# A decoder step with forgetting attention: decode logits and their extreme in one instruction, probability copies ahead of Exp

**Profile.** The page is one execution under the profiler, slowest core; times in us unless marked ns, Lnnn a source line. Parts: engine busy times, 40 slices in busy tenths (PEclk is TensorE's granted clock), DMA queues, the critical chain, the costliest instruction groups (busy, mean ns, idle before and its releaser), DMA issues.

```text
span 2156.3 us, 44565 instructions
## 1 busy us (share of the span) xinstructions
PE 2084.2 (97%) x17411; PEld 2024.7 (94%) x17411; DVE 1591.8 (74%) x2492; ACT 1016.3 (47%) x1927; POOL 308.9 (14%) x491
## 2 busy tenths in 40 slices
PE   9999997888999989999999999998999999999999
PEld 7999996666899989999999999998999999999999
DVE  6766644564433598888888888899888888888876
ACT  5333323344523355555555555565545454545554
POOL 2310002444211051111111111110000000000000
PEclk9999999898999999999999999999999999999999
DMA  5323325764232324645454554576455555555554
GB/s 166 95 81 93 87 74 195 254 214 149 79 85 84 85 79 136 167 124 165 127 158 139 147 149 137 159 227 194 142 145 143 144 143 144 143 145 142 164 162 113
DMA packets 437179, 300.97 MB, mean 140 GB/s; under 512 B 17618, under 2 KB 407476, under 8 KB 437028
## 3 DMA queue, kind: packets, MB, share of 16 engines
q1 hardware_dynamic: 423812, 266.46, 43.9%
q0 software_dynamic: 13168, 32.53, 4.5%
q10 hardware_dynamic: 48, 0.02, 0.0%
HBM read 260.20 MB, written 38.73 MB: 139 GB/s over the span
## 4 chain that ended last, share of the span: by engine, by line
PE 88%; DVE 5%; issue 2%; DMA 2%; ACT 2%; SPq 1%; POOL 0%; ACTq 0%; DVEq 0%
PE ps L2425 10%; PE ps L2428 10%; PE ps L2427 10%; PE ps L2487 10%; PE ps L2489 10%; PE ps L2488 10%; PE ps L2097 7%; PE ps L2098 7%; PE ps L2101 7%; PE ps L2277 1%; PE ps L2303 1%; PE ps L2322 1%; DMA d_raw<-u_rows 1%; PE ps L2341 1%; PE ps L2289 1%
## 5 line engine op out<-in xcount | busy, mean ns | idle before, releaser
L2487 PE MATMUL ps<-d_fac,w_hi 128*128 128x272 f32 x1792 | 523.4, 292 | 10.0 <-DVE w_lo L1911 4.5
L2489 PE MATMUL ps<-d_fac,w_lo 128*128 128x272 f32 x1792 | 518.0, 289 | 0.0
L2488 PE MATMUL ps<-d_fac,w_hi 128*128 128x272 f32 x1792 | 516.5, 288 | 0.0
L2487 PEld LDWEIGHTS ps<-d_fac,w_hi 128*128 128x128 f32 x1792 | 337.2, 188 | 16.0 <-issue 12.6
L2097 PE MATMUL ps<-act_lo,w_hi 128*128 128x272 f32 x1280 | 350.1, 291 | 1.9 <-DVE act_lo L1661 1.9
L2098 PE MATMUL ps<-act_hi,w_hi 128*128 128x272 f32 x1280 | 346.7, 289 | 0.0
L2488 PEld LDWEIGHTS ps<-d_fac,w_hi 128*128 128x128 f32 x1792 | 337.6, 188 | 0.0
L2489 PEld LDWEIGHTS ps<-d_fac,w_lo 128*128 128x128 f32 x1792 | 337.0, 188 | 0.0
L2101 PE MATMUL ps<-act_hi,w_lo 128*128 128x272 f32 x1280 | 266.4, 289 | 0.0
L2097 PEld LDWEIGHTS ps<-act_lo,w_hi 128*128 128x128 f32 x1280 | 242.1, 189 | 5.4 <-issue 3.8
L2098 PEld LDWEIGHTS ps<-act_hi,w_hi 128*128 128x128 f32 x1280 | 242.0, 189 | 0.0
(11 more groups left out here) (296 smaller groups left out, 4407.3 us busy)
## 6 DMA issues: line engine op xcount, KB each, us to landing
w_raw<-in_w_up SPq DMA_DIRECT2D x128, 512.0 KB, 6.4
w_raw<-in_w_down SPq DMA_DIRECT2D x100, 512.0 KB, 5.0
w_raw<-in_w_qkv SPq DMA_DIRECT2D x48, 512.0 KB, 3.8
u_rows<-t_buf POOLq DMA_DIRECT2D x128, 136.0 KB, 2.1
d_raw<-u_rows SPq DMA_DIRECT2D x31, 544.0 KB, 4.1
v_page<-in_cache_v SPq DMA_DIRECT2D x64, 256.0 KB, 5.2
w_raw<-in_w_o SPq DMA_DIRECT2D x32, 512.0 KB, 3.9
d_raw<-u_rows SPq DMA_DIRECT2D x31, 408.0 KB, 5.6
```

Of the source, the lines that this page charges most:

```text
L2487: pe.matmul(out, wh[:, c % 4], lo, start=start and c == 0, stop=False, skip_group_check=not start)
L2488: pe.matmul(out, wh[:, c % 4], hi, start=False, stop=False, skip_group_check=not start)
L2489: ins = pe.matmul(out, wl[:, c % 4], hi, start=False, stop=c == UC - 1, skip_group_check=not start)
```

**Timings so far.**

| | us |
|---|---|
| median of 3 runs | 2152.17 (2146.15 to 2153.68) |
| the profiled execution | 2157.95 |
| its span | 2156.3 |
| PE busy | 2084.2 (97%) |
| DVE busy | 1591.8 (74%) |
| ACT busy | 1016.3 (47%) |
| POOL busy | 308.9 (14%) |

**Task.**

```python
def fox_attention(q, k, v, c_q, c_k, q_offset, q_block):
    """logit[t,s] = q_t.k_s/sqrt(HD) + c[t] - c[s] for s <= t. Swept over query blocks."""
    ...
        s = jnp.einsum('btkgd,bskd->bkgts', qi, k, preferred_element_type=F32) * scale
        logits = s + (cqi[..., :, None] - ck[..., None, :])
        ...
        p = jax.nn.softmax(jnp.where(causal, logits, -jnp.inf), axis=-1)
        return jnp.einsum('bkgts,bskd->btkgd', p.astype(v.dtype), v)

def reference(...):
        ...
        k_all = jnp.concatenate([gather_past(cache_k[i], page_table).astype(ks_.dtype), ks_], axis=1)
        v_all = jnp.concatenate([gather_past(cache_v[i], page_table).astype(vs.dtype), vs], axis=1)
            ...
            mix_p = fox_attention(qp, kp, vp, c_p, c_p, 0, FOX_Q_BLOCK)
            mix_s = fox_attention(qs, k_all, v_all, c_s[:, past_len:], c_s, past_len, qs.shape[1])
        ...
        hp = hp + mix_p @ w_o[i]
        hs = hs + mix_s @ w_o[i]
        hp = hp + sq_relu_mlp(hp, mlp_norm[i], w_up[i], w_down[i])
        hs = hs + sq_relu_mlp(hs, mlp_norm[i], w_up[i], w_down[i])
```

**Patch.** For each decode sequence one reducing instruction writes the negated logits of the 1024 cached keys and their least value, begun from the least value of the four new keys, which a second such instruction gives; four instructions, a maximum and a bias operation stood there. The term of the query, which is the same for all keys of a row, is left out, since softmax doesn't change by it, and Exp reads with scale -1. Keys stand in the order of the score banks (i, page, row), so c_cache is stored in that order (32 stores for 8), and each value page is loaded to 32 partitions, four rows to each, in the halves of v_page. ScalarE copies turned probabilities of unit u - 3 ahead of Exp of unit u. VectorE takes a unit's reciprocal at the end of its own slot. The turned queries are loaded ahead of the first key pages, and the clearing of c_dec comes after their store. Left out of the diff below are allocations, semaphores and the wait at L1527, which now counts 32 stores.

```diff
...
@@
         u_rows = nc.dram_tensor("u_rows", [DFF // P // 2, P, 7, HALF], F32).ap()
-        c_cache = nc.dram_tensor("c_cache", [NB, NH, NPG, PAGE], F32).ap()
+        c_cache = nc.dram_tensor("c_cache", [NB, NH, DB, NPG, R], F32).ap()
...
@@
                 for g in range(NKV):
-                    rows = c_cache[b, g * GRP:(g + 1) * GRP].rearrange("h n p -> h (n p)")
+                    rows = c_cache[b, g * GRP:(g + 1) * GRP].rearrange("h i n r -> h (i n r)")
                     sp.dma_start(c_dec[g * R:g * R + RQ, b % 2, :],
@@
                     load_c_row(0)
-            sp.wait_ge(c_cached, 16 * NPG)
+            sp.wait_ge(c_cached, 16 * NPG * DB)
             sp.wait_ge(cdec_zeroed, 1)
@@
                     sp.wait_ge(s_pv, b - 1)
-                sp.dma_start(v_page[:, b % 2, p, :], vp[bass.ds(reg, 1)].rearrange("o p f -> p (o f)")
-                             ).then_inc(v_loaded[b % 2], 16)
+                q, h = p % DB, p // DB
+                sp.dma_start(v_page[q * R:(q + 1) * R, b % 2, :, :].rearrange("r (i h) f -> r h i f", h=2)[:, h],
+                             vp[bass.ds(reg, 1)].rearrange("o (i r) f -> r (o i) f", r=R)).then_inc(v_loaded[b % 2], 16)
             sp.wait_ge(kv_turned, 1)
+            sp.wait_ge(q_stored, Q_STORED)
+            for j in range(DB):
+                sp.dma_start(q_rows[:, j].rearrange("p b g r -> p (b g r)"),
+                             q_store[j * R:(j + 1) * R, :].unsqueeze(0).to_broadcast([P // R, R, NB * NH * DS])
+                             ).then_inc(q_loaded, 16)
             for p in range(NPG):
                 load_k_page(0, p, ahead[p])
-            sp.wait_ge(q_stored, Q_STORED)
-            for j in range(DB):
-                sp.dma_start(q_rows[:, j].rearrange("p b g r -> p (b g r)"),
-                             q_store[j * R:(j + 1) * R, :].unsqueeze(0).to_broadcast([P // R, R, NB * NH * DS])
-                             ).then_inc(q_loaded, 16)
@@
             for p in range(NPG):
-                pool.dma_start(c_cache[:, :, p, :].rearrange("b h p -> h b p"), c_pg[p * NH:(p + 1) * NH]
-                               ).then_inc(c_cached, 16)
+                for i in range(DB):
+                    pool.dma_start(c_cache[:, :, i, p, :].rearrange("b h r -> h b r"),
+                                   c_pg[p * NH:(p + 1) * NH, :, i * R:(i + 1) * R]).then_inc(c_cached, 16)
@@
             pool.wait_ge(head_done, NKV + NH)
-            nc.gpsimd.memset(c_dec[:], 0.0).then_inc(cdec_zeroed, 1)
             nc.gpsimd.tensor_copy(q_all.rearrange("p (b n i) -> p b n i", b=NB, i=DS),
             pool.dma_start(q_store, q_all).then_inc(q_stored, 16)
+            nc.gpsimd.memset(c_dec[:], 0.0).then_inc(cdec_zeroed, 1)
             pack(0)
@@
             def s_exps(b):
-                act.wait_ge(s_bias, b + 1)
-                nc.scalar.activation(sprob[:, 0:PAST + DS], sprob[:, 0:PAST + DS], ACT.Exp,
-                                     bias=s_nbias[:, b % 2], accum_out=s_rsum[:, b % 2]).then_inc(s_exp, 1)
+                act.wait_ge(s_logit, 2 * b + 2)
+                nc.scalar.activation(sprob[:, 0:PAST + DS], sprob[:, 0:PAST + DS], ACT.Exp, scale=-1.0,
+                                     bias=s_nmax[:, b % 2], accum_out=s_rsum[:, b % 2]).then_inc(s_exp, 1)
@@
             for u in range(NU + VALUE_LAG):
+                if u >= TURN_LAG and u - TURN_LAG < NU:
+                    take_pT(u - TURN_LAG)
                 if u < NU:
@@
                     nc.scalar.copy(late_v, v_tok[:, :, (NKV - 1) * P:NKV * P]).then_inc(kv_act, 1)
-                if u >= TURN_LAG and u - TURN_LAG < NU:
-                    take_pT(u - TURN_LAG)
                 for b in seq_at(u, 2):
@@
                 dve.wait_ge(sel_made, n + 1)
-                nc.vector.scalar_tensor_tensor(out=tok_mask[:, n:n + 1], in0=tok_sel[:, n - 1:n], scalar=BIG,
+                nc.vector.scalar_tensor_tensor(out=tok_mask[:, n:n + 1], in0=tok_sel[:, n - 1:n], scalar=-BIG,
                                                in1=tok_mask[:, n - 1:n], op0=ALU.mult, op1=ALU.add
@@
                 dve.wait_ge(sel_made, 1 + DS)
-                nc.vector.tensor_tensor(new_key[:], new_sum[:], tok_mask[:].unsqueeze(1).to_broadcast([P, NB, DS]),
-                                        ALU.add).then_inc(new_spread, 1)
-                dve.wait_ge(new_spread, 2)
-                nc.vector.tensor_tensor(new_sum[:], new_sum[:], tok_sel[:].unsqueeze(1).to_broadcast([P, NB, DS]),
-                                        ALU.mult).then_inc(new_spread, 1)
-                dve.wait_ge(new_spread, 3)
-                nc.vector.tensor_reduce(new_q[:], new_sum[:], AX.X, ALU.add).then_inc(new_spread, 1)
+                nc.vector.scalar_tensor_tensor(out=new_key[:], in0=new_sum[:], scalar=-1.0 / SCALE,
+                                               in1=tok_mask[:].unsqueeze(1).to_broadcast([P, NB, DS]),
+                                               op0=ALU.mult, op1=ALU.add).then_inc(new_spread, 1)
...
@@
             dve.wait_ge(csum_done, 2)
-            nc.vector.tensor_copy(pg_off[:], ps[:, 6, 0:NB]).then_inc(csum_evac, 1)
+            nc.vector.tensor_scalar(pg_off[:], ps[:, 6, 0:NB], -1.0 / SCALE, None, ALU.mult).then_inc(csum_evac, 1)
             dve.wait_ge(csum_evac, 2)
-            nc.vector.tensor_tensor(c_pg[:], c_pg[:], pg_off[:].unsqueeze(2).to_broadcast([P, NB, PAGE]), ALU.add
-                                    ).then_inc(csum_evac, 1)
+            nc.vector.scalar_tensor_tensor(out=c_pg[:], in0=c_pg[:], scalar=-1.0 / SCALE,
+                                           in1=pg_off[:].unsqueeze(2).to_broadcast([P, NB, PAGE]),
+                                           op0=ALU.mult, op1=ALU.add).then_inc(csum_evac, 1)
             with dve.Fori(4, NH // 2) as i:
@@
                         dve.wait_ge(s_small, b + 1)
-                        nc.vector.scalar_tensor_tensor(out=sprob[:, PAST:PAST + DS], in0=ps[:, bank, SEQ - DS:SEQ],
-                                                       scalar=SCALE, in1=s_ckn[:, b % 2], op0=ALU.mult, op1=ALU.subtract
-                                                       ).then_inc(s_logit, 1)
+                        nc.vector.tensor_tensor_reduce(out=sprob[:, PAST:PAST + DS], in0=ps[:, bank, SEQ - DS:SEQ],
+                                                       in1=s_ckn[:, b % 2], scale=-SCALE, scalar=BIG, op0=ALU.add,
+                                                       op1=ALU.min, accum_out=s_least[:]).then_inc(s_logit, 1)
                 if t == 0:
@@
-            def s_biases(b):
-
-                k = b % 2
-                dve.wait_ge(cdec_loaded[k], 64 * (b // 2 + 1))
-                c_end = c_dec[:, k, PAST - 1:PAST]
-                nc.vector.tensor_scalar(s_ckn[:, k], new_key[:, b, :], c_end, None, ALU.add)
-                nc.vector.tensor_tensor(s_cq[:, k], new_q[:, b:b + 1], c_end, ALU.add).then_inc(s_small, 1)
+            def s_gates(b):
+
+                dve.wait_ge(cdec_loaded[b % 2], 64 * (b // 2 + 1))
+                nc.vector.tensor_scalar(s_ckn[:, b % 2], new_key[:, b, :], c_dec[:, b % 2, PAST - 1:PAST], None, ALU.add
+                                        ).then_inc(s_small, 1)
-                k = b % 2
                 dve.wait_ge(seq_scored, b + 1)
-                logits_of = sprob[:, 0:PAST].rearrange("p (n i r) -> p i n r", i=DB, r=R)
-                gates_of = c_dec[:, k].rearrange("p (n i r) -> p i n r", i=DB, r=R)
-                for i in range(DB):
-                    ins = nc.vector.scalar_tensor_tensor(out=logits_of[:, i],
-                                                         in0=seq_part[:, i].rearrange("p (n r) -> p n r", r=R),
-                                                         scalar=SCALE, in1=gates_of[:, i],
-                                                         op0=ALU.mult, op1=ALU.subtract)
-                ins.then_inc(s_logit, 1)
-
-            def s_maxima(b):
-                k = b % 2
-                dve.wait_ge(s_logit, 2 * b + 2)
-                nc.vector.tensor_reduce(s_nmax[:, k], sprob[:, 0:PAST + DS], AX.X, ALU.max, negate=True
-                                        ).then_inc(s_max, 1)
-                dve.wait_ge(s_max, b + 1)
-
-                nc.vector.scalar_tensor_tensor(out=s_nbias[:, k], in0=s_nmax[:, k], scalar=s_cq[:, k], in1=s_cq[:, k],
-                                               op0=ALU.subtract, op1=ALU.add).then_inc(s_bias, 1)
+                dve.wait_ge(s_logit, 2 * b + 1)
+                nc.vector.tensor_tensor_reduce(out=sprob[:, 0:PAST].rearrange("p (i n) -> p i n", i=DB), in0=seq_part,
+                                               in1=c_dec[:, b % 2].rearrange("p (i n) -> p i n", i=DB), scale=-SCALE,
+                                               scalar=s_least[:], op0=ALU.add, op1=ALU.min, accum_out=s_nmax[:, b % 2]
+                                               ).then_inc(s_logit, 1)
@@
```

(17 more changed lines are left out.)

**Outcome.** New time over old: 1.010, so slower.

The changed kernel takes 2171.31 us (median of 4 runs, 2168.34 to 2176.24) against 2150.49 us (2146.15 to 2153.68) of the kernel before on the same chip: ratio 1.010, 95% interval 1.0073 to 1.0128. It is 20.8 us slower, and 17 us outside the range. The profiled execution took 2168.34 us.

What follows compares the result with a forecast made beforehand. It took the attention stage, about 345 to 545 us, as the bound: 11 + 9 - 4 + 2 - 3 = 15 us gained, less some 2 us for value pages, likeliest 2139 us, range 2126 to 2154.

Steps and rivals of the forecast that it cites:

- value pages on a quarter of the partitions: Value page loads for decode: writing each page to a quarter of the partitions costs some 2 us.
- the strongest way to the other side: Value transfers and small stores run slowly, pages late, 3 us per sequence against 1 gained: 2168 us; slower by over 0.5%: 0.13.
- the one instruction for logits and extreme: VectorE, attention stage: one reducing instruction of 1.25 us saves 1.4 us eight times, 11 us, nearly all on the path.
- the copies ahead of Exp: ScalarE, attention stage: copying turned probabilities first takes back a third to a half of TensorE's 23.0 us wait, 9 us.
- Exp behind the decode scores: Attention stage: where decode scores precede turned probabilities, the exponential waits for them, some 0.5 us eight times, -4 us.
- 32 stores in place of 8: Cumulative gate stores: about 17 us to issue, VectorE some 6 us late, half hidden by TensorE's buffers, 3 us lost.
- the 6 foreseen: VectorE, before its second head of the next round: some 6 us late from waiting for the gate stores.
- the queries loaded first: Turned queries ahead of the keys: takes most of the 5.2 us wait, but the stretch is full of transfers, 2 us.
- Own-slot reciprocals: VectorE's reciprocal at the end of its own slot: given nothing.
- the value term: The some 2 us loss given to value pages written to a quarter of the partitions each.

**Why the prediction was wrong.**

The main cause: the change writes each value page to 32 neighbouring partitions in place of all 128. That alone, put into the kernel before, made it 20.2 us slower (2168.83 for 2148.66 us, ratio 1.0112), and the changed kernel was 20.8 us slower. Taken out of the changed kernel alone, by writing the same pieces to every fourth partition (which gives another decode output for the same work), it gave 27.5 us back (2171.31 to 2143.76). The value pages' own delay (9 for 5 us to landing) cost TensorE 6.6 us in two waits. But above all they keep the DMA engines busy 0.94 of the stretch from 364 to 545 us in place of 0.65 at about the same rate (214 and 208 GB/s), and key pages and the prompt's gate rows land after 13 us in place of 5. GpSimd waits up to 14.7 us for a gate row, 81.9 us in all for 24.3 before, ahead of normalisations that TensorE needs; VectorE waits 22.1 us for rows that GpSimd masks, for 3.0 before.

- The prediction gave value pages on a quarter of the partitions 2 us. This is the step that failed: it measured 20 to 28. Slow value transfers stood there as part of the strongest way to the other side, at 3 us a sequence and 2168 us, which is close to what came; it was held unlikely, though the DMA engines were already 0.65 busy in that stretch. That it would hit the other tiles' transfers more than its own was not seen, so that the nearness of that 2168 is in part luck.
- The prediction gave the one instruction for logits and extreme 11 us, as if all of VectorE's saving were on the path. The size of the instruction was right (1.25 us). With it made twice the kernel took 4.3 us more for 10.6 us of VectorE's time, so by the same share the saved 11 us would be worth about 4.5: an estimate from lengthening the instruction and not from shortening it. Which engine took up the rest wasn't measured.
- It gave the copies ahead of Exp 9 us and took 4 back for Exp behind the decode scores. The net 5 measured 1.5, within the scatter (order undone in the changed kernel with spread value pages), and 3.5, with 1.9 to 8 inside the interval (order alone in the kernel before). The waits for copies did go, but others came: with the order alone changed, 21.6 us of them from 364 to 545 us gave way to 13.1 us more for copies of outputs, 8.8 for the decode Exp and 6.7 for normalised probabilities. VectorE waited 2.83 us for an Exp behind decode scores, as foreseen.
- It took 3 us for 32 stores in place of 8. Merging them gave 3.0 us back (2143.76 to 2140.74, the ranges overlap), and VectorE's wait was 4.58 us for the 6 foreseen. This step was right as far as the runs can tell.
- It gave the queries loaded first 2 us. Alone they changed nothing (ratio 1.0008, 0.9992 to 1.0024): the wait for queries became one for the first key page, 11.1 us on VectorE and 13.9 on TensorE.
- Own-slot reciprocals were given nothing, and moving them back changed nothing measurable (2141.27 for 2140.74).

Without the value term the terms so measured are 4.5 + 1.5 to 3.5 - 3 + 0, so 3 to 5 us, for 15 predicted; the changed kernel with spread value pages is 4.9 us faster than before. By this measure the rest of the sum was too large by a factor of three. But a kernel with all parts of the change, with value pages on all 128 partitions and 8 stores, took 2134.41 us, 14.3 us faster than before. Less the 3 us that the stores are worth, that is some 11 us for the 15 predicted, with a second Exp for each sequence already paid. Why it lies 6 us below the kernel with spread pages and 8 stores isn't settled; with the spread pages GpSimd waits 54.6 us for gate rows, and 26.4 without, so they may still cost something. So it is shown that the value pages turned the sign, and open whether the rest was worth 5 us or 11.

The Trainium skill, "SBUF — State Buffer", section "Door 1: The DMA port swizzle", states that a DMA reaches 8 of 16 ports with partitions 0 to 31 or 0 to 63 and all 16 with 128. The runs agree: 32 partitions in a row and 32 spread over 64 give 2171 and 2172 us, 32 spread over all 128 give 2144 us. They show times and landings, not ports.

**What to carry to other kernels.**

When a change alters where transfers land, ask for the engines' time and not for the bytes, and ask who else is in the queues: a transfer that nobody waits for can hold up those that are waited for. Choose partitions that spread over all 128 even for a part of a tile. When an instruction on an engine that isn't the bottleneck gets shorter, don't count its saving in full; make it twice in an experiment and see how much comes out.

**What the runs showed of the hardware.**

- Loading 256 KB to 32 partitions took 8.8 us to landing where those were neighbours or every second one of a half, and 5.0 where they were every fourth of 128, in the same pieces. Meanwhile transfers of the same size to other tiles took 12 to 13.6 us in place of about 5.
- Behind four broadcast transfers of 256 KB the next key page landed 14.6 us after its issue, and 17.3 us after the first of the four was issued; behind the same bytes in 16 transfers without broadcast, 2.7 and 10.9 us. The Trainium skill, "DMA: Bandwidth & Descriptors", section "Rules for kernel authors", says that an outermost broadcast dimension of c copies confines a transfer to at most c engines. The trace agrees: with these broadcasts of 4 copies in flight the 16 engines were busy 0.25 of 3.5 us, at 91 GB/s.
- GpSimd's issue of a store took 0.53 us, the same for 512 byte and 128 byte pieces, and 0.64 us with four times as many pieces in one.
